# The last unit's rows of a mixture of experts: scattered into DRAM by indirect DMA, or returned by one-hot products on TensorE

## The diff under test

The order of the units becomes ...S, P at the end in place of ...P, S. The last unit's result is no longer added to `x_rows` by indirect DMA. Its one-hot matrices are turned (`hot_turned`), the rows that the ten units before it have summed are loaded into `x` while it is still being computed (`x_base`), and ten products of the turned one-hot matrices with `ye` are added to `x` by VectorE. The next layer's norm and the outputs then take `x` from SBUF. The norm's scaled rows go into `w_last` and not back into `x`, and all its sums of squares are ScalarE's. In routing, the counts of rows before a tile come from sums on VectorE and three products in place of six; the tokens' shares are worked out after the order of the experts is known. `idle_products` are products of constants into a bank that nobody reads at that time, 9 after the last routing product and 6 after the first lists. The work on finished attention rows is spread over three steps.

```diff
-KINDS = "SSPABABABPS"
+KINDS = "SSPABABABSP"
-ADDS = sum(len(parts) for parts in SEGMENTS)
+ADDS = sum(len(parts) for parts in SEGMENTS[:-1])
+LAST = UNITS - 1
+X_SLOT = SLOTS + 1
...
-        s = last_use.index(min(last_use))
+        s = min((s for s in range(SLOTS_MOE) if s != X_SLOT or last_unit_of(q) < LAST), key=lambda s: last_use[s])
...
+        hot_t = xe_t[:, 1 - LAST % 2, 3:8, :]
+        xn_t = w_last[:, :].rearrange("p (t n) -> p t n", t=SAMPLE)
...
SyncE:
-                sp.wait_ge(layer_go, l + 1)
...
+                if l == 0:
                     (loads of x, as before)
+                else:
+                    for t in range(TILES):
+                        sp.wait_ge(x_in[t], l * 16 + 16)
+                        sp.sem_inc(tick, 1)
+                        sp.dma_start(x_rows[t * P:t * P + rows_of[t], :], x[0:rows_of[t], t, :]).then_inc(x_out, 16)
...
-            sp.wait_ge(layer_go, DEPTH + 1)
-            sp.dma_start(o["y_prompt"].rearrange("b s d -> (b s) d"), x_rows[0:SEQ, :]).then_inc(final_out, 16)
+            for t in range(SAMPLE):
+                sp.wait_ge(x_in[t], DEPTH * 16 + 16)
+                sp.sem_inc(tick, 1)
+                sp.dma_start(y_prompt[t * P:(t + 1) * P, :], x[:, t, :]).then_inc(final_out, 16)
...
TensorE:
+                def idle_products(count):
+                    for i in range(count):
+                        pe.matmul(bank[5][:, :], ident, const[:, 0:4 * P], start=True, stop=True)
+
+                idle_products(9)
                 pe.wait_ge(m_ok, l + 1)
-                pe.matmul(bank[7][:, 0:width + EXPERTS], cs("before"), chosen, start=True, stop=True)
-                for later in range(1, TILES + 1):
-                    mm = pe.matmul(bank[7][:, later * EXPERTS:width + EXPERTS], ones,
-                                   chosen[:, 0:(TILES + 1 - later) * EXPERTS], start=False, stop=True,
-                                   skip_group_check=True)
+                pe.matmul(bank[7][:, 0:width + EXPERTS], ones, by_four, start=True, stop=True)
+                pe.matmul(bank[7][:, width:width + EXPERTS], ones, chosen[:, 0:EXPERTS], start=False, stop=True,
+                          skip_group_check=True)
+                pe.matmul(bank[7][:, 0:width], cs("before"), chosen, start=False, stop=True,
+                          skip_group_check=True).then_inc(cum_ps, 1)
...
                 for u in range(FIXED):
                     early_list(u)
+                idle_products(6)
                 gathered(0)
...
+                def hot_turned():
+                    for t in range(TILES):
+                        dst = bank[5][:, t * P:(t + 1) * P] if t < SAMPLE else bank[4][:, 0:P]
+                        mm = pe.matmul(dst, hot[:, LAST % 2, t, :], ident_h, start=True, stop=True)
+                    mm.then_inc(hot_ps, 1)
+
+                for u in range(LAST - 1):
+                    gate_or_up(u + 1, 0)
+                    turn_hidden(u)
+                    gate_or_up(u + 1, 1)
+                    gathered(u + 2)
+                    down(u)
+                gate_or_up(LAST, 0, range(KC // 2))
+                turn_hidden(LAST - 1)
+                gate_or_up(LAST, 0, range(KC // 2, KC))
+                down(LAST - 1)
+                gate_or_up(LAST, 1)
+                hot_turned()
+                turn_hidden(LAST)
+                down(LAST)
...
-                pe.wait_ge(layer_go, l + 2)
+                pe.wait_ge(y_ok, l * 2 * UNITS + 2 * UNITS + 1)
+                pe.wait_ge(hot_t_ok, l + 1)
+                for t in range(TILES):
+                    if t >= 2:
+                        pe.wait_ge(x_in[t - 2], l * 16 + 32)
+                    for j in range(2):
+                        mm = pe.matmul(bank[2 * ((t + 1) % 2) + j][0:rows_of[t], :],
+                                       hot_t[:, (t + 1) % TILES, 0:rows_of[t]], ye[:, LAST % 2, j * F:(j + 1) * F],
+                                       start=True, stop=True)
+                    mm.then_inc(fin_ps, 1)
...
ScalarE:
-                square(0)
-                rooted(0)
-                act.wait_ge(ss_ok, l * 3 + 1)
...
+                for t in range(TILES):
+                    square(t)
+                    rooted(t)
...
GpSimd:
-                for e in range(UNITS):
+                for e in range(LAST):
                     if e + 3 < UNITS:
                         gather(e + 3)
                     add_rows(e)
-                pool.wait_ge(y_add, adds_before(l, UNITS))
+                pool.wait_ge(y_add, adds_before(l, LAST))
...
-                pool.sem_inc(layer_go, 1)
+                pool.wait_ge(slot_used[X_SLOT], l * loads_of(X_SLOT) + loads_of(X_SLOT))
+                for t in range(TILES):
+                    pool.dma_start(x[0:rows_of[t], t, :], x_rows[t * P:t * P + rows_of[t], :]).then_inc(x_base, 16)
...
VectorE:
-                tt(few[:, 6, :], few[:, 2, :], few[:, 1, :], ALU.subtract)
-                v.drain().then_inc(r_d, 1)
-                v.wait_ge(r_e, l * 2 + 1)
...
+                tt(by_two[:, 2 * EXPERTS:], chosen_after[:, EXPERTS:], chosen_after[:, 0:blocks], ALU.add)
+                v.drain()
+                tt(by_four, by_two[:, 2 * EXPERTS:], by_two[:, 0:blocks], ALU.add)
                 v.drain().then_inc(m_ok, 1)
...
                 v.tensor_copy(order_i[0:1, :], ranks[0:1, 3, :]).then_inc(order_ok, 1)
+                shares_of_tokens()
...
+                v.wait_ge(x_base, l * 16 * TILES + 16 * TILES)
+                for t in range(TILES):
+                    n = rows_of[t]
+                    v.wait_ge(fin_ps, l * TILES + t + 1)
+                    for j in range(2):
+                        xs = x[0:n, t, j * F:(j + 1) * F]
+                        last = tt(xs, xs, bank[2 * ((t + 1) % 2) + j][0:n, :], ALU.add)
+                    last.then_inc(x_in[t], 16)
```

More of the change, by code:

```diff
@@ L131, in slot_plan @@
     for u in range(UNITS):
-        steps += [(u + 1, 0), (u + 1, 1)] * (u + 1 < UNITS) + [(u, 2)]
+        if u == LAST - 1:
+            steps += [(LAST, 0), (u, 2), (LAST, 1)]
+        else:
+            steps += [(u + 1, 0), (u + 1, 1)] * (u + 1 < UNITS) + [(u, 2)]
     last_use = [-1] * SLOTS_MOE
@@ L393, in hybrid_step @@
         x_again = sem("x_again")
+        x_out = sem("x_out")
+        x_base = sem("x_base")
+        hot_ps = sem("hot_ps")
+        hot_t_ok = sem("hot_t_ok")
+        fin_ps = sem("fin_ps")
         page_in = [sem(f"page_in{s}") for s in range(8)]
@@ L673, in _ @@
                 if l + 1 < DEPTH:
-                    for s in sorted((3, 4, 5), key=lambda s: LAST_USE[s]):
+                    soon = [s for s in (4, 5, 3) if LAST_USE[s] < max(LAST_USE)]
+                    for s in soon:
                         layer_weights(s, l + 1)
@@ L679, in _ @@
                     load_heads(sp, l + 1)
-                    layer_weights(0, l + 1)
+                    for s in (3, 4, 5, 0):
+                        if s not in soon:
+                            layer_weights(s, l + 1)
                 sp.wait_ge(spill_ok, l + 1)
@@ L695, in _ @@
                         sp.sem_inc(tick, 1)
-            sp.wait_ge(layer_go, DEPTH + 1)
-            sp.dma_start(o["y_prompt"].rearrange("b s d -> (b s) d"), x_rows[0:SEQ, :]).then_inc(final_out, 16)
-            sp.dma_start(o["y_sample"].rearrange("b s d -> (b s) d"), x_rows[SEQ:TOK, :]).then_inc(final_out, 16)
-            sp.wait_ge(final_out, 32)
+            y_prompt = o["y_prompt"].rearrange("b s d -> (b s) d")
+            for t in range(SAMPLE):
+                sp.wait_ge(x_in[t], DEPTH * 16 + 16)
+                sp.sem_inc(tick, 1)
+                sp.dma_start(y_prompt[t * P:(t + 1) * P, :], x[:, t, :]).then_inc(final_out, 16)
+            sp.wait_ge(x_in[SAMPLE], DEPTH * 16 + 16)
+            sp.sem_inc(tick, 1)
+            sp.dma_start(o["y_sample"].rearrange("b s d -> (b s) d"), x[0:DEC, SAMPLE, :]).then_inc(final_out, 16)
+            sp.wait_ge(final_out, 16 * TILES)
             sp.wait_ge(u_out, DEPTH * 48)
@@ L950, in _ @@
                         values(n - 1)
-                    if n % 4 == 2 and n > 4:
-                        turn_o(n // 4 - 1)
+                    if n % HEADS == 3 and n > HEADS:
+                        turn_o(n // HEADS - 1)
                     if n == 5:
@@ L1368, in _ @@
                                        accum_out=small[0:DEC * SUBS, 10:11]).then_inc(dec_e, 1)
-                    if n % 4 == 2 and n > 4:
-                        heads_out(n // 4 - 1)
+                    if n % HEADS == 3 and n > HEADS:
+                        heads_out(n // HEADS - 1)
                 act.wait_ge(dec_o, l + 1)
@@ L1419, in y_half, with hot_out @@
                         .then_inc(y_ok, 1)
+                def hot_out():
+                    act.wait_ge(hot_ps, l + 1)
+                    act.activation(hot_t[:, 1:TILES, :], bank[5][:, :].rearrange("p (t n) -> p t n", t=SAMPLE), ACT.Copy)
```

(110 more changed lines are left out.)

118 lines of the change are left out of this document (54 added, 64 removed).

## The program it belongs to

```python
def hier_moe(h, w_rg, w_re, w_gate, w_up, w_down):
    x = h.reshape(B * T, D)
    gp = jax.nn.softmax((x @ w_rg).astype(jnp.float32), axis=-1)
    g_idx = jnp.argmax(gp, axis=-1)                     # 1 of 4 groups
    g_w = jnp.max(gp, axis=-1)
    el = take_along_axis((x @ w_re).reshape(-1, 4, 4), g_idx[:, None, None], axis=1)[:, 0]
    tv, ti = lax.top_k(el, 2)                           # 2 of its 4 experts
    tw = jax.nn.softmax(tv, axis=-1) * g_w[:, None]
    gates = jnp.sum(one_hot(g_idx[:, None] * 4 + ti, 16) * tw[..., None], axis=1)
    act = jax.nn.silu(x @ w_gate[e]) * (x @ w_up[e]) * gates[..., e]   # for each expert e
    y = sum over e of act @ w_down[e]

for l in range(DEPTH):
    h = rmsnorm(xp, norm1_g[l])
    q, k, v, u = project(h, w_in[l], ...)
    ...                                                  # attention, convolution
    xp = xp + jnp.concatenate([att, cnv], axis=-1) @ w_out[l]
    xp = xp + hier_moe(rmsnorm(xp, norm2_g[l]), ...)
```

## Where the time went without the edit

| what | value |
| --- | --- |
| median of 3 runs | 1394.11 us (1391.1 to 1395.38) |
| the profiled execution, its own time | 1395.06 us |
| its span | 1393.2 us |
| busy share of TensorE matmul, VectorE, ScalarE, GpSimd | 85%, 40%, 19%, 15% |
| DMA from 1206 to 1340 us (experts of layer 1) | 394 GB/s, mean busy share 1.02 |
| DMA from 1340 to 1363 us | 69 GB/s, mean busy share 0.24 |
| granted TensorE clock from 1062 to 1079 us, and 1079 to 1090 us (routing, first gather) | 0.54, 0.50 of full speed |
| granted TensorE clock from 1363 us to the end | 0.68 of full speed |

### One profiled run, no edit

One profiled execution on the slowest core, in us unless ns is written; L12 is line 12 of the kernel. 1 busy time (PEld: TensorE's weight loads), 2 busy tenths in 40 slices (PEclk: granted clock), 3 DMA queues, 4 the chain that ended last, 5 costly groups with the idle time before them and its releaser, 6 DMA issues.

```text
span 1393.2 us, 17881 instructions
## 1 busy us (share of the span) xinstructions
PE 1190.3 (85%) x5908; PEld 537.4 (39%) x5908; DVE 559.3 (40%) x1152; ACT 260.4 (19%) x1094; POOL 205.8 (15%) x161
## 2 busy tenths in 40 slices
PE   4989996999678999889378999878996789998893
PEld 3444444445333333223143444454453333332231
DVE  4569966642462101100047699656324621010000
ACT  2003564221100000000010236433201000000000
POOL 0004751000010021110100056500000100211201
PEclk9989997799879999999769999867997799998997
DMA  9601552484277999997680035504842779999963
GB/s 300 246 1 60 151 163 68 122 302 196 108 295 279 401 389 396 393 393 270 217 266 0 1 98 161 174 8 140 310 170 108 302 260 398 386 396 395 391 232 82
DMA packets 104507, 314.54 MB, mean 226 GB/s; under 512 B 12489, under 2 KB 13059, under 8 KB 104349
## 3 DMA queue, kind: packets, MB, share of 16 engines
q1 hardware_dynamic: 90880, 281.10, 54.1%
q0 software_dynamic: 8032, 17.59, 5.1%
q10 hardware_dynamic: 5500, 14.67, 2.8%
HBM read 294.84 MB, written 33.87 MB: 236 GB/s over the span
## 4 chain that ended last, share of the span: by engine, by line
PE 59%; DVE 17%; DMA 14%; issue 3%; DVEq 3%; SPq 1%; ACT 0%; POOLq 0%; POOL 0%; ACTq 0%
PE pair L1092 11%; DMA ring<-in_w_gate 10%; PE pair L999 9%; PE bank L1092 8%; PE pair L1119 7%; PE pair L791 5%; PE pair L750 5%; DVE bank L1669 4%; PE bank L710 4%; DVE conv L1655 3%; DMA x_rows<-qk_t,rows_g 2%; PE bank L791 2%; PE pair L864 2%; DVE u_t L1554 2%; PE pair L867 1%
## 5 line engine op out<-in xcount | busy, mean ns | idle before, releaser
L1092 PE MATMUL bank<-ring,probs 128*32 128x512 f32 (+2 forms) x736 | 152.9, 642 | 26.0 <-DMA ring<-in_w_gate 26.0
L1092 PE MATMUL pair<-ring,probs 128*32 128x512 f32 (+2 forms) x832 | 163.7, 609 | 6.0 <-DMA ring<-in_w_gate 4.1
L1119 PE MATMUL pair<-ring,v_rows 128*32 128x512 f32 (+2 forms) x704 | 141.9, 594 | 1.9 <-DVE qk_t L2101 1.9
L1554 DVE TENSOR_TENSOR probs<-bank,vec_g 128x512 f32<-128x512 f32 x44 | 28.3, 686 | 285.7 <-PE bank L710 285.7
L791 PE MATMUL pair<-ring,feat 128*128 128x512 f32 (+1 forms) x320 | 137.2, 609 | 1.6 <-ACT v_rows L1265 1.6
L750 PE MATMUL pair<-feat,ring 128*128 128x512 f32 x256 | 119.9, 632 | 9.1 <-DVE u_t L1554 8.1
L1513 POOL DMA_INDIRECT x_rows<-qk_t,rows_g x38 | 57.6, 1517 | 455.3 <-DVE qk_t L2101 309.5
L1669 DVE SCALAR_TENSOR_TENSOR bank<-u_t,conv_w,bank 128x512 f32<-128x512 f32 x142 | 107.2, 755 | 11.4 <-issue 0.9
L1502 POOL DMA_INDIRECT qk_t<-xn_rows,rows_g x22 | 23.9, 1086 | 411.3 <-DVE rows_g L2005 349.7
L1092 PEld LDWEIGHTS bank<-ring,probs 128*32 128x32 f32 (+2 forms) x736 | 45.4, 129 | 99.9 <-issue 73.2
L1092 PEld LDWEIGHTS pair<-ring,probs 128*32 128x32 f32 (+2 forms) x832 | 51.9, 126 | 81.2 <-issue 76.8
(11 more groups left out here) (285 smaller groups left out, 1644.9 us busy)
## 6 DMA issues: line engine op xcount, KB each, us to landing
ring<-in_w_gate SPq DMA_DIRECT2D x26, 2048.0 KB, 20.1
ring<-in_w_down SPq DMA_DIRECT2D x24, 2048.0 KB, 21.9
ring<-in_w_up SPq DMA_DIRECT2D x22, 2048.0 KB, 18.7
ring<-in_w_in SPq DMA_DIRECT2D x10, 2048.0 KB, 14.1
x<-in_cache_k SPq DMA_DIRECT2D x64, 256.0 KB, 3.3
x<-in_cache_v SPq DMA_DIRECT2D x64, 256.0 KB, 2.8
w_last<-in_w_gate SPq DMA_DIRECT2D x4, 2048.0 KB, 9.6
x<-in_w_up SPq DMA_DIRECT2D x4, 2048.0 KB, 19.5
```

The lines of the kernel that those rows point to most:

```text
L1092: mm = pe.matmul(bank[2 + 2 * b + j][rows, :], xe_t[:, b, k, rows], slots[s][:, k * F:(k + 1) * F], start=(k == 0), stop=(k == KC - 1))
L1119: mm = pe.matmul(bank[j][rows, :], hid_t[:, b, k, rows], slots[s][:, k * D + j * F:k * D + (j + 1) * F], start=(k == 0), stop=(k == FC - 1))
L1554: return v.tensor_tensor(out, in0, in1, op)
```

## On the chip

The kernel now needs 4.0% less time.

The kernel after takes 1337.03 us (median of 4 runs, 1333.58 to 1343.03) against 1393.62 us before: a ratio of 0.9600, 95% interval 0.9562 to 0.9638.

The account below looks back on a forecast made before the run. It took DMA round trips to bound the path from the last down product to the rows' next use. Gains 16 + 6.5 + 8 + 8 = 38 us, 4 kept back, gave 1360 us, between 1343 and 1377.

Parts of the forecast that it names:

- The list of what the change acts on: Gains named: layer 0's end 16 us, layer 1's end 6.5, order of the last two units 8, routing 8.
- The last unit's adds and the reload of the sums leave the path: End of each layer: scaling, ten products and a trailing add, 11 us, replace them; gains 16 us in layer 0, 6.5 in layer 1.
- the term for the reload: End of a layer: 4 us kept back from the summed gain for a reload of sums not quite hidden.
- The order of the last two units: Two-expert unit last: the earlier single unit waits for one gate matrix fewer, TensorE waits less; 4 us a layer.
- Routing and a faster clock: Routing: half of 2.21 us of products goes, VectorE stops waiting for shares, first unit runs faster, slots free earlier; 4 us a layer.
- The clock term: First unit after routing: a faster clock shortens its 3.77 us, within the 4 us a layer put on routing.
- The way it could have ended slower: Last unit's six matrices wait for earlier units' slots, sums' reload comes after its down: 22 us a layer, 1404 us; chance 0.04.

## Review

### Why the time fell by more than the prediction said

Two things made most of the gain, about half each: attention gave 26.8 us of the 61.5 by which the profiles differ, and the ends of the layers, where the two-expert unit now comes last and its rows come back by TensorE, gave 28.2. The prediction had only the ends and routing. It forecast 1360 us, a gain of 34; measured was 1337.0 against 1393.6, a gain of 56.6, and the main cause of what it missed is attention. The change also cuts VectorE's work on a finished tile of attention rows into three steps between softmaxes. That part alone, in the kernel before, brought 1372.2 us against 1398.4 on the same chip: 26 us. With the block joined again in the kernel after, the time rose from 1337.0 to 1358.3 us.

The mechanism is order on one engine, not load: in the kernel before VectorE is busy 54.7 of the stage's 91.9 us, but three times a layer it works 5.9 us in one piece on rows that are needed much later, while the next head's softmax waits behind them, and with it TensorE and ScalarE (7.65 us of idle ScalarE at one such place). Most of what the block costs does not show as waiting. The same 377 matmul instructions keep TensorE busy for 73.8 and 77.3 us in the two layers, at a granted clock of 0.80 and 0.77 of full speed; with the block cut, in an otherwise unchanged kernel, for 64.9 and 64.6 us at 0.87 and 0.89; with the block joined again the clock is back at 0.81 and 0.83. Some 22 of the 27.8 us that the two stages lost are such shorter products.

The Trainium skill's page "Perfetto Trace Analysis", in "Optimizing Scalar/DVE Operations", says: "If Scalar/Vector aren't saturated, but are causing bubbles on other engines, breaking up instructions may allow work to be completed sooner." The trace agrees in kind, though a block of instructions was cut here and no single instruction: with the block cut, the same work of VectorE (54.4 us busy, 54.7 before) took 80.0 us of stage in place of 91.9.

Point by point, as the prediction put it:

- **The list of what the change acts on: this is the step that failed.** The prediction named the end of a layer and routing, and took for the sum only what lies there. Attention, which gave 26.8 us in the profiles, had no term, though the description of the change names the work on finished attention rows. Nor had the start, where the first projection comes at 23.5 us in place of 28.3; ScalarE took over VectorE's three passes of squares of 1.2 us there, but no run shows that this is why. Projections and convolution moved by +2.0 and -5.9 us in the two layers. In layer 1 this returns in every profile (169 to 170 us with the changed norm and ends, 173 to 175 without), and no run says which edit does it.
- **The last unit's adds and the reload of the sums leave the path: right for the adds, and for the reload in layer 1 alone.** In layer 1 ten products took 8.92 us where 8.9 were put, and the stretch behind the last down product fell from 21.6 to 13.5 us, where 15 were forecast; the end came 2.2 us after the last add, where 4 were put for a store. (Those 4 were estimated from 6.15 us as the whole old reload; that is its last part, and the whole took some 9 us from its first issue.) In layer 0 the stretch fell by 6.5 us, from 42.2 to 35.7; 16 had been put, less 4 for a reload that is not quite hidden. There the term for the reload was mis-sized: VectorE stood 10.4 us until it had landed. Less these 10.4, the stretch is some 25 us, where 26 were put. In two more runs with the same end of a layer VectorE stood 8.9 and 5.8 us.
- **The order of the last two units, put at 4 us a layer: right in kind, too small, and more than a side effect.** It shortens the way to the last down product by 7.0 and 6.6 us. The order alone, in the kernel before, gave 18 us by the ratio of the runs (0.9869; medians 1378.5 against 1400.0), of which 14 lie in the ends of the layers. The reason given, that TensorE waits less for weights, shows in that run: 11.2 us of such waits in layer 1 in place of 16.1. And the return by TensorE needs the order: with the return but the old order the time was 1363.8 us and the stretches behind the last down product were 42.0 and 21.5 us, as before the change. The reason for that is the chain of indirect adds, each of which starts when the one before has landed. On that the Trainium skill's page "DMA: Bandwidth & Descriptors", in "Rules for kernel authors", has accumulating DMAs on the same bytes wait for the earlier one's semaphore; the trace shows this kernel doing so, and no run here tried adds side by side. With the two-expert unit last but one, the sums wait for two such adds, and the reload is issued 3 us after the last down product; with the single unit there, it is issued 1 us before the end of the last down product in layer 0 and 6 us before it in layer 1. Together the ends of the layers gave 28.2 us, where the prediction's terms came to 26.5.
- **Routing and a faster clock, put at 4 us a layer: wrong.** From the out projection's last tile to the first product the stretch went from 36.6 to 36.8 and from 38.7 to 37.1 us, and the units ahead of the long waits took 1.7 and 2.0 us more. The counts did come 3.9 us earlier in layer 1, measured from the last routing product. But the tokens' shares, moved behind the experts' order, take 2.0 us on VectorE ahead of the first unit's features, and VectorE is what the first product waits for. The clock term failed with it: the products of constants raise the granted clock to 1.00, TensorE then has little to do for 4.8 us, and in layer 1 the first unit's first products run at 0.50 of full speed (1.2 GHz) and take the same 3.77 us as before (3.60 in place of 3.78 in layer 0). Without the products of constants the kernel takes 1337.4 us, the same as with them.
- **The way it could have ended slower** (the last unit waits for slots, the reload comes after its down product) is half seen: in layer 0 the reload does end behind the down product, by 11 us, and this still leaves a gain.

The parts, by the profiles: attention 26.8 us, the order of the last two units 14, the return by TensorE with the rearranged end on top of it 14, all else 6.5. They come to 61.5, of which the medians show 56.6. Attention and the order were each measured alone, by 26 and 18 us of the whole time. The return was not: its 14 us are read from profiles, and with the ends of the layers of the two other runs that share them it would be 13 or 17. The products of constants gave nothing that the runs can show.

### What to carry to other kernels

Before sizing the step that a change is named after, go through every part of its diff and give each stage it touches a term; here the part without a term was worth nearly half the gain. On an engine that works in order, look for blocks of results that nobody needs soon and put them between the operations that others wait for, even if that engine is only 60% busy, and compare the granted clock of the stage as well as its waits. Moving a last sum to another engine paid here only where the sums it is added to were ready in time: order the work so that the last but one piece has the shortest chain behind it, and check that a warmed clock lasts until the work that it is meant for.

### What the runs showed of the hardware that was not expected

The granted clock did not keep: dense products of constants for 7.1 us and turns for 1.1 us brought it to 1.00 of full speed; then came 4.8 us with 0.57 us of TensorE work, and the first unit's products behind them ran at 0.50. In attention it was a large part of the cost of a wait: 0.80 and 0.77 with VectorE's block, 0.87 and 0.89 without, over the same 377 matmul instructions.

The same indirect add took longer where more else was moved: in the kernel before the last three adds took 7.17 to 8.86 us in layer 0, in a stretch at 280 GB/s with the next layer's weights, and the first two of them 4.39 and 5.55 us in layer 1, at 96 GB/s. The last part of the reload took 10.06 us in layer 0 of the kernel after, and was hidden in layer 1. No run changed the traffic alone.
